# A decoder step with 32 experts: down weights as one 16 KB-per-partition transfer on ScalarE's queue, gate and up on SyncE's

## The diff under test

SyncE's queue now carries both halves of gate and up, one behind the other, and ScalarE's queue carries down alone, as one transfer of 16 KB per partition. The slots, the points at which they are released and the bytes stay as they were; the same holds for the overflow loop, which loads on SyncE's queue. The diff, cut to its core:

```diff
-    dn_d = a["down_rows"].rearrange("e p (c x) -> e c p x", c=2)
+    dn_d = a["down_rows"]
...
-            def load_down(e, s):
-                sp_e.dma_start(dn_place[s][:, 0:2048], dn_d[bass.ds(e, 1), 0].rearrange("o p x -> p (o x)")).then_inc(dn_loaded[s], 16)
-
...
             load_gates(1, 1, 0)
+            load_gates(1, 1, 1)
 
             sp_e.wait_ge(gathered[0], 16)
-            load_down(0, 0)
             load_gates(2, 2, 0)
-            load_down(1, 1)
-            load_down(2, 2)
+            load_gates(2, 2, 1)
 
             def following(e, s):
 
                 sp_e.wait_ge(gu_ps, RB * e + RB)
                 load_gates(e + 3, s, 0)
-                sp_e.wait_ge(dn_ps, RB * e + RB)
-                load_down(e + 3, s)
+                load_gates(e + 3, s, 1)
...
-                down(e, dn_place[s], lambda: pe.wait_ge(dn_loaded[s], 32 * rounds))
+                down(e, dn_place[s], lambda: pe.wait_ge(dn_loaded[s], 16 * rounds))
...
-            def load_gates(e, s):
-                ac.dma_start(gu_place[s][1], gu_d[bass.ds(2 * e + 1, 1)].rearrange("o p x -> p (o x)")).then_inc(gu_loaded[s][1], 16)
-
             def load_down(e, s):
-                ac.dma_start(dn_place[s][:, 2048:4096], dn_d[bass.ds(e, 1), 1].rearrange("o p x -> p (o x)")).then_inc(dn_loaded[s], 16)
-
-            load_gates(1, 1)
+                ac.dma_start(dn_place[s], dn_d[bass.ds(e, 1)].rearrange("o p x -> p (o x)")).then_inc(dn_loaded[s], 16)
...
             ac.wait_ge(gathered[0], 16)
             load_down(0, 0)
-            load_gates(2, 2)
             load_down(1, 1)
             load_down(2, 2)
...
                 silu(e)
-                if load:
-                    load_gates(e + 3, s)
                 rows_back(e, s, before)
                 if load:
                     ac.wait_ge(dn_ps, RB * e + RB)
                     load_down(e + 3, s)
```

More of the change, by code:

```diff
@@ L544, in _ @@
                         sp_e.dma_start(gu_place[1][c], gu_d[bass.ds(2 * e + c, 1)].rearrange("o p x -> p (o x)")).then_inc(ov_load, 16)
-                        sp_e.dma_start(dn_place[1][:, c * 2048:(c + 1) * 2048], dn_d[bass.ds(e, 1), c].rearrange("o p x -> p (o x)")).then_inc(ov_load, 16)
+                    sp_e.dma_start(dn_place[1], dn_d[bass.ds(e, 1)].rearrange("o p x -> p (o x)")).then_inc(ov_load, 16)
                     sp_e.wait_ge(scattered[0], 16 * i + 16 * (SLOT_USES[0] + 1))
@@ L1032, in _ @@
                 with pe.Fori(0, count) as i:
-                    pe.wait_ge(ov_load, 64 * i + 64)
+                    pe.wait_ge(ov_load, 48 * i + 48)
                     gate_up(i + NE, 0, gu_place[1], lambda c: None)
```

## What the kernel has to compute

```python
# D_MODEL = 1024, D_EXPERT = 512, N_EXPERTS = 32, two experts per token
def expert_block(args):
    xb, e = args
    return (jax.nn.silu(xb @ w_eg[e]) * (xb @ w_eu[e])) @ w_ed[e]
```

## Where the time went without the edit

| what | value |
|---|---|
| median of the runs | 1113.03 us |
| profiled execution, its own time | 1111.08 us |
| its span in the profile | 1109.3 us |
| TensorE busy in the span | 1021.5 us (92%) |
| TensorE busy, 600 to 700 us | 99.02 of 100 us, at 409 GB/s, DMA share 1.01 |
| TensorE busy, 700 to 800 us | 90.01 of 100 us, at 394 GB/s, DMA share 0.98 |
| TensorE busy, 800 to 900 us | 93.27 of 100 us, at 377 GB/s, DMA share 0.95 |
| TensorE busy, 900 to 1000 us | 87.10 of 100 us, at 365 GB/s, DMA share 0.96 |
| TensorE busy, 1030 to 1060 us | 29.36 of 30 us, at 222 GB/s, DMA share 0.61 |

### Its profile

How to read it: one execution, slowest core, us unless ns; L and a number is a source line. 1 busy time by engine, 2 the same in 40 slices (tenths; PEclk the granted TensorE clock), 3 DMA queues, 4 the chain that set the end, 5 groups by cost and what they waited for, 6 DMA issues and landing times. The chain is left out here.

```text
span 1109.3 us, 30843 instructions
## 1 busy us (share of the span) xinstructions
PE 1021.5 (92%) x12960; PEld 792.5 (71%) x12960; DVE 624.5 (56%) x1386; ACT 286.8 (26%) x600; POOL 217.2 (20%) x193
## 2 busy tenths in 40 slices
PE   9999999999999899995999999999899998989880
PEld 8999998899997678874566665656565655656650
DVE  2699999810126728477367655445445453535435
ACT  3322321232225662011122222122121212212123
POOL 2453440232210014002111112111111212110100
PEclk9999999999998999996899999999999999999995
DMA  8467834136423521326999999999999999999624
GB/s 293 166 252 269 313 116 162 67 138 219 151 86 139 204 82 64 127 81 245 390 372 409 402 418 403 403 403 380 395 358 401 380 357 378 345 376 348 259 74 164
DMA packets 45696, 293.55 MB, mean 265 GB/s; under 512 B 11519, under 2 KB 15231, under 8 KB 26173
## 3 DMA queue, kind: packets, MB, share of 16 engines
q1 hardware_dynamic: 22285, 163.96, 38.3%
q10 hardware_dynamic: 12624, 102.63, 22.8%
q0 software_dynamic: 10720, 25.98, 7.9%
HBM read 286.83 MB, written 41.12 MB: 296 GB/s over the span
## 5 line engine op out<-in xcount | busy, mean ns | idle before, releaser
L978 PE MATMUL ps<-region_b,scratch 128*32 128x256 f32 x2976 | 174.7, 389 | 24.3 <-DMA region_b<-in_gate_up_rows 24.3
L978 PE MATMUL ps<-region_a,scratch 128*32 128x256 f32 x3168 | 180.3, 381 | 10.5 <-DMA region_a<-in_gate_up_rows 10.5
L995 PE MATMUL ps<-z_conv_gates,x_columns 128*32 128x256 f32 x3072 | 172.1, 379 | 0.0
L1718 DVE STREAM_TRANSPOSE scratch<-x_columns 32x256 f32<-32x256 f32 x384 | 165.8, 432 | 9.7 <-DMA x_columns<-h_rows,token_rows 3.6
L978 PEld LDWEIGHTS ps<-region_b,scratch 128*32 128x32 f32 x2976 | 107.5, 112 | 85.5 <-issue 26.3
L978 PEld LDWEIGHTS ps<-region_a,scratch 128*32 128x32 f32 x3168 | 113.8, 111 | 71.0 <-issue 15.8
L995 PEld LDWEIGHTS ps<-z_conv_gates,x_columns 128*32 128x32 f32 x3072 | 110.4, 110 | 55.3
L1375 DVE SCALAR_TENSOR_TENSOR z_conv_gates<-scratch,column_vectors,z_conv_gates 128x512 f32<-128x512 f32 x240 | 143.0, 673 | 0.0
L1724 DVE SCALAR_TENSOR_TENSOR x_columns<-ps,column_vectors,x_columns 128x128 f32<-128x128 f32 x96 | 33.7, 351 | 166.8 <-ACT x_columns L1272 165.0
L1272 ACT ACTIVATE x_columns<-ps 128x128 f32<-128x128 f32 x96 | 26.6, 277 | 377.6 <-PE ps L978 377.6
L579 PE MATMUL ps<-z_split,region_b_split 128*128 128x272 f32 x384 | 111.2, 290 | 0.0
(11 more groups left out here) (266 smaller groups left out, 1337.9 us busy)
## 6 DMA issues: line engine op xcount, KB each, us to landing
region_b<-in_gate_up_rows SPq DMA_DIRECT2D x21, 2048.0 KB
region_a<-in_gate_up_rows ACTq DMA_DIRECT2D x21, 2048.0 KB, 42.2
z_conv_gates<-in_down_rows SPq DMA_DIRECT2D x32, 1024.0 KB
z_conv_gates<-in_down_rows ACTq DMA_DIRECT2D x32, 1024.0 KB
region_a<-in_gate_up_rows SPq DMA_DIRECT2D x12, 2048.0 KB
region_b<-in_w_in_pairs SPq DMA_DIRECT2D x20, 1024.0 KB, 5.0
region_b<-in_gate_up_rows ACTq DMA_DIRECT2D x10, 2048.0 KB
region_b<-in_cache_tiles POOLq DMA_DIRECT2D x16, 768.0 KB, 4.9
```

The source lines that it names most:

```text
L978: last = pe.matmul(ps[j * R:(j + 1) * R, r, 0:2 * QF], ecols[s][:, r, 4 * c + k, :], w[:, k, j, :], start=c + k == 0, stop=c + k == 4)
L995: last = pe.matmul(ps[j * R:(j + 1) * R, RB + r, 0:QD], hcols[:, r, k * R:(k + 1) * R], w[:, k, j, :], start=k == 0, stop=k == KF - 1)
L1718: last = ve.transpose(ecols[s][q * R:(q + 1) * R, r, :, :].rearrange("p k c -> p (k c)"), xg[s][r * R:(r + 1) * R, q * QD:(q + 1) * QD])
```

## Measured

Slower: a run takes 0.67% more time than it did.

The changed kernel takes 1120.18 us, median of four runs (1118.74 to 1121.5), against 1112.71 us for the kernel before in the same comparison: ratio 1.0067, 95% interval 1.005 to 1.0085. It is slower by 7.5 us. Every ratio in this text compares the fast executions of two kernels alone, so it can differ a little from the ratio of the medians beside it.

A forecast was written before the change was run, and what follows sets the result against it. The prediction took the weight stream to bound the expert stage from about 700 us. Up to 10 us off the waits, less 1 to 2 us for SyncE's queue alone, gave about 9 us off: 1104 us, range 1088 to 1118 us.

The forecast's parts named there:

- the weight stream binds from about 700 us: Expert stage: TensorE loses 34.8 us there, all waiting for gate and up, none for down; these waits are the ceiling.
- what counts is the engines' time per byte: DMA weight stream: loads are issued early enough; bytes stay, and 8,192 down packets of 8 KB become 4,096 of 16 KB.
- a pair of 8 KB packets merged saves 62 ns, 16 us in all: Down loads: 0.5 us saved per expert over 32 experts; about 19 run while the stream binds, so up to 10 us.
- The 340 ns for the small packet: Down loads: time of an 8 KB packet, from 8 KB rows streaming at 385 GB/s with one queue at work.
- SyncE's queue alone is a little slower than both: SyncE's queue, alone about a third of each period: 385 GB/s against 409 for both, taking back 1 to 2 us.
- halves in series shift waits but not the stream: Gate and up loads: TensorE can start on c = 0 before c = 1 lands; no gain in the stream claimed.
- The way to the other side: Down's own queue takes half the engines, putting 4 MB (10 us) ahead of needed gates: about 1122 us; chance of slower 0.25.

## Looking back

### Why the prediction was wrong

The main cause of the 7.5 us lost: the DMA engines serve two busy queues packet for packet, so with packets of 16 KB on both queues a down load, one third of an expert's bytes, takes about half of the engines from gate and up, which TensorE needs sooner. Four kernels show it. With 16 KB packets on both queues (the change) the kernel took 1.0067 of the time before; with 8 KB for down beside 16 KB for the gates on the same two queues 1.0021; with 8 KB on both 1.0068; with all weights on one queue in the order of use, in 16 KB packets, 0.9976. From 618 to 622 us, with both loads under way, the first moved 0.79 MB of gates and 0.79 MB of down, the second 1.11 and 0.53, the third 0.75 and 0.76.

The Trainium skill, in "DMA: Bandwidth & Descriptors", section "Queues, rings and completion order", states that each engine takes turns between the queues that have work, at packet granularity. The second of these kernels agrees: from 616 to 622 us its two queues moved 116 and 112 packets, of 16 KB and 8 KB.

Point by point:

- That the weight stream binds from about 700 us and that only waits for gate and up cost: this held for the kernel before. TensorE waited 34.8 us for weights before and 40.9 us after, all for gate and up; but after the change the waits begin at about 630 us.
- That what counts is the engines' time per byte: this is the step that failed. The order in which bytes come counts as well. From 600 to 650 us the engines were full before and after (share 1.01) and moved 408 and 406 GB/s, yet TensorE waited 3.1 us for gates where it had waited for none. It did not wait for down at all: bytes of down that it did not need yet had taken the place of gates. From 650 to 700 us the waits for gates went from 1.0 to 4.9 us, but there the engines also moved less (391 GB/s at a share of 0.97; before 409 at 1.01), and no run separates the two. By expert 10 the kernel lagged 9.9 us behind the kernel before, and 9.5 us thirteen experts later, so the loss was made once, between about 630 and 720 us. That it is a lead of loaded gates, used up once, is a reading of the traces, not the result of a run.
- That a pair of 8 KB packets merged saves 62 ns, 16 us in all: the term was mis-sized. In the expert stage an 8 KB packet took 324 ns and a 16 KB one 644 ns, so a pair saves about 4 ns, 4,096 pairs over 16 engines 1 us. The 340 ns for the small packet came from a misread row. The slices of 2.7 us at 385 GB/s between 30 and 139 us hold 16 packets of about 64 KB and 16 small ones, no row of 8 KB. Where rows of 8 KB stream alone, as from 49.5 to 51.5 us, they took 310 ns each and ran at 414 GB/s. The kernel before, from 65.4 to 68.1 us (such a slice) and from 49.5 to 51.5 us:

```profile
DMA packets 32, 1.05 MB, mean 388 GB/s; under 512 B 16, under 2 KB 16, under 8 KB 16
...
DMA packets 101, 0.83 MB, mean 414 GB/s; under 512 B 0, under 2 KB 0, under 8 KB 0
q1 hardware_dynamic: 101, 0.83, 97.9%
```

- That SyncE's queue alone is a little slower than both, 1 to 2 us back: not seen, and drawn from the same misread row. All weights on that one queue took 1109.14 us, ratio 0.9976.
- That halves in series shift waits but not the stream: consistent with the trace, where TensorE starts on the c = 0 half and then waits 3.76 us for c = 1; no run tested it alone.
- The way to the other side, down going ahead of gates, with 1122 us, was the right one; its chance of 0.25 was too low. But it had been put to the queue of its own. The runs put it to the ratio of the packets: with 8 KB packets the queue of its own cost 0.2%, not 0.7%.

What stays open: issuing down later on its own queue, so that it cannot run ahead by more than one expert, did not help (1120.69 us). It left the engines idle more (share 0.93 from 700 to 1000 us, 0.95 in the changed kernel) and kept packets of 16 KB on both queues. How much of its loss belongs to each was not separated; in a single queue, holding 2 MB less outstanding at an unchanged order took 1.9 us more, which is not clear of noise. The 0.2% left with 8 KB down packets was not followed up.

### What to carry to other kernels

When a weight stream is the limit and goes over two queues, look at what each queue's packets weigh: while both had work here, bytes were shared as the packet sizes, not as the need. Either keep each queue's mix in the order of use, use one queue in that order, or choose packet sizes in the ratio of the bytes needed (here 16 KB and 8 KB for two to one). Price a packet from a stretch in which it alone fills the engines, and check with the packet count that it does; a mean GB/s of a slice does not tell which packets it holds. Test a gain in bandwidth against the time at which the first needed byte arrives.

### What the runs showed of the hardware

- One hardware queue carried the whole weight stream as fast as two: 409 GB/s from 600 to 700 us in both cases, 1109.14 us against 1112.28.
- Between 8 and 16 KB the packet size hardly mattered to the engines: 324 ns for 8 KB and 644 ns for 16 KB.
- Two busy queues shared the engines by packets and not by bytes: from 618 to 622 us 0.79 to 0.79 MB with 16 KB packets on both, 0.75 to 0.76 with 8 KB on both, 1.11 to 0.53 with 16 KB on one and 8 KB on the other.
- Down as two transfers of 64 partitions each, one on each queue, brought the whole stream to 228 GB/s with full engines, and the kernel to 1454.52 us, though two thirds of the bytes, the gates, still went over 128 partitions. The Trainium skill, in "SBUF — State Buffer", section "Door 1: The DMA port swizzle", states that partitions 0 to 63 reach only half of the DMA ports. That may be a part of the 228 GB/s, but it does not by itself tell why the gates slowed too, and no run here tried another split: the cause is open.
